# The residual of the out-projection moved from VectorE into TensorE's accumulation

**Trace summary.** The page is one execution under the profiler, slowest core; times in us unless marked ns, Lnnn a source line. Parts: engine busy times, 40 slices in busy tenths (PEclk is TensorE's granted clock), DMA queues, the critical chain, the costliest instruction groups (busy, mean ns, idle before and its releaser), DMA issues.

```text
span 1535.1 us, 18729 instructions
## 1 busy us (share of the span) xinstructions
PE 1490.5 (97%) x7044; PEld 1232.7 (80%) x7044; DVE 1204.4 (78%) x1188; ACT 930.4 (61%) x777; POOL 23.3 (2%) x28
## 2 busy tenths in 40 slices
PE   7999999999999999999999999999999999999994
PEld 7868888888858888888878888878888888888883
DVE  4884644436884798898888899879889889889886
ACT  6442444335533377777767777767777777777773
POOL 1000000000000000000000000000000000000000
PEclk9998999999997999999999999999999999999998
DMA  9432555535332399999989999998999999999990
GB/s 348 171 128 92 190 169 190 192 118 192 111 124 99 109 339 366 372 358 378 347 293 361 379 356 367 377 331 309 373 364 366 369 355 336 369 374 361 360 389 33
DMA packets 171345, 430.46 MB, mean 280 GB/s; under 512 B 6720, under 2 KB 23104, under 8 KB 154992
## 3 DMA queue, kind: packets, MB, share of 16 engines
q1 hardware_dynamic: 170256, 423.22, 76.6%
q0 software_dynamic: 992, 5.93, 1.0%
HBM read 428.08 MB, written 1.05 MB: 280 GB/s over the span
## 4 chain that ended last, share of the span: by engine, by line
PE 90%; DVE 6%; issue 3%; ACT 1%; DMA 0%; DVEq 0%; ACTq 0%; POOLq 0%
PE bank L547 25%; PE bank L549 25%; PE bank L548 25%; PE bank L534 3%; PE bank L823 2%; DVE split L1292 1%; PE bank L902 1%; PE bank L581 1%; PE bank L582 1%; PE bank L583 1%; PE bank L915 1%; DVE work L1682 1%; PE bank L689 1%; DVE x_tok L1283 1%; DVE stats L1275 0%
## 5 line engine op out<-in xcount | busy, mean ns | idle before, releaser
L1292 DVE TENSOR_TENSOR split<-ring,split 128x2048 fp32r<-128x2048 f32 (+1 forms) x397 | 900.3, 2274 | 216.9 <-ACT split L1021 216.3
L1021 ACT CAST split<-ring 128x2048 fp32r<-128x2048 f32 (+1 forms) x397 | 753.1, 1899 | 235.9 <-PE bank L549 235.7
L547 PE MATMUL bank<-split,xs 128*128 128x512 f32 (+3 forms) x1248 | 488.2, 391 | 7.8 <-DVE hs L1569 4.1
L548 PE MATMUL bank<-split,xs 128*128 128x512 f32 (+3 forms) x1248 | 479.9, 385 | 4.2 <-issue 4.2
L549 PE MATMUL bank<-split,xs 128*128 128x512 f32 (+3 forms) x1248 | 480.5, 385 | 0.0
L547 PEld LDWEIGHTS bank<-split,xs 128*128 128x128 f32 x1248 | 237.5, 190 | 53.3 <-issue 5.7
L549 PEld LDWEIGHTS bank<-split,xs 128*128 128x128 f32 x1248 | 236.5, 189 | 50.1 <-issue 4.6
L548 PEld LDWEIGHTS bank<-split,xs 128*128 128x128 f32 x1248 | 236.9, 190 | 41.9
L547 PE MATMUL bank<-split,hs 128*128 128x512 f32 x536 | 209.5, 391 | 1.4 <-DVE hs L1569 1.4
L549 PE MATMUL bank<-split,hs 128*128 128x512 f32 x536 | 208.6, 389 | 0.0
L548 PE MATMUL bank<-split,hs 128*128 128x512 f32 x536 | 208.6, 389 | 0.0
(11 more groups left out here) (204 smaller groups left out, 914.2 us busy)
## 6 DMA issues: line engine op xcount, KB each, us to landing
ring<-moe_gate SPq DMA_DIRECT2D x112, 1024.0 KB, 7.2
ring<-moe_up SPq DMA_DIRECT2D x112, 1024.0 KB, 7.3
ring<-moe_down SPq DMA_DIRECT2D x112, 1024.0 KB, 6.8
ring<-w_in SPq DMA_DIRECT2D x16, 1024.0 KB, 7.9
ring<-ffn_gate SPq DMA_DIRECT2D x11, 1024.0 KB, 5.1
ring<-ffn_up SPq DMA_DIRECT2D x11, 1024.0 KB, 5.0
ring<-ffn_down SPq DMA_DIRECT2D x11, 1024.0 KB, 5.1
ring<-w_out SPq DMA_DIRECT2D x8, 1024.0 KB, 4.9
```

Source lines behind the costliest of these rows:

```text
L547: mm(o, ah, hi[:, kk, cols], start=first and kk == 0, stop=False)
L548: mm(o, ah, lo[:, kk, cols], start=False, stop=False)
L1021: copy(run.parts(i)[0], run.raw(i)[:, 0:k * n].rearrange("p (k n) -> p k n", k=k)).then_inc(hi_ok, 1)
L1292: tt(lo, run.raw(i)[:, 0:k * n].rearrange("p (k n) -> p k n", k=k), hi.bitcast(F32), ALU.subtract).then_inc(lo_ok, 1)
```

**Starting point.**

- time, median of 3 runs: 1530.32 us (1528.57 to 1533.98)
- profiled execution: its own time, its span: 1537.22 us, 1535.1 us
- TensorE (PE) busy: 1490.5 us, 97% of the span
- VectorE (DVE) busy: 1204.4 us, 78%
- ScalarE (ACT) busy: 930.4 us, 61%
- chain of waits, by engine: PE 90%, DVE 6%, issue 3%, ACT 1%

**Computes.**

```python
ALPHA = (2 * DEPTH) ** 0.25        # DEPTH = 2

def layer_norm(x, g, b):
    mu = jnp.mean(xf, -1, keepdims=True)
    var = jnp.mean(jnp.square(xf - mu), -1, keepdims=True)
    y = (xf - mu) * lax.rsqrt(var + LN_EPS) * g + b
...
    mix = jnp.concatenate([ml_out, at_out], -1) @ w_out[l]
    x = layer_norm(ALPHA * x + mix, ln1_g[l], ln1_b[l])
    # then: dense SwiGLU (layer 0) or 8 experts, top 2 (layer 1), residual, second norm
```

**Change tried.** A diagonal matrix with ALPHA on its diagonal joins the constants. For each of the four sums, TensorE first multiplies it with the 512 columns of `x_tok` in plain f32 (start=True), and the products accumulate onto that. VectorE's statistics and its subtraction of the mean read the four banks directly; the addition is gone. The subtraction now works in halves of 512 columns.

```diff
+K_ALPHA = 1953
+K_END = 2081
...
+    t[:, K_ALPHA:K_ALPHA + P] = np.float32(ALPHA) * (p == f)
...
+        alpha = cst[:, K_ALPHA:K_ALPHA + P]
...
                     return product(bank[4 + 2 * t + c][:, :], run, q,
                                    lambda kk: [xs[:, m, 2 * q + kk, t * P:(t + 1) * P] for m in range(2)], 2,
-                                   slice(c * CH, (c + 1) * CH), q == 0, q == 3)
+                                   slice(c * CH, (c + 1) * CH), False, q == 3)
+
+                def residual(t, c):
+
+                    mm(bank[4 + 2 * t + c][:, :], alpha, x_tok[:, t, c * CH:(c + 1) * CH], start=True, stop=False)
...
                 scores(7)
+                pe.wait_ge(xs_lo, XS_MIX[l] + 1)
+                residual(0, 0)
                 values(3)
-                pe.wait_ge(xs_lo, XS_MIX[l] + 1)
                 ml_filler(0, 0)
                 prob_transposes(6)
                 ml_filler(0, 1)
                 values(4)
                 pe.wait_ge(xs_lo, XS_MIX[l] + 2)
+                residual(0, 1)
                 ml_filler(1, 0)
                 prob_transposes(7)
                 ml_filler(1, 1)
...
                 values(7)
+                for c in range(2):
+                    residual(1, c)
                 for q in range(2):
                     for c in range(2):
                         i = projected(1, q, c)
...
-                def residual(t, c):
-                    g = 2 * t + c
-                    if g < 3:
-                        dve.wait_ge(op_mm[l], g + 1)
-                    else:
-                        dve.wait_ge(w_read, out_run(l).count(4))
-                    half = x_tok[:, t, c * CH:(c + 1) * CH]
-                    return stt(half, half, ALPHA, bank[4 + g][:, :], ALU.mult, ALU.add)
-
-                layer_norm(l, 0, x_tok, residual)
+                for t in range(T):
+                    for c in range(2):
+                        g = 2 * t + c
+                        if g < 3:
+                            dve.wait_ge(op_mm[l], g + 1)
+                        else:
+                            dve.wait_ge(w_read, out_run(l).count(4))
+                        s = step(nc.vector.bn_stats(stats[:, t, c, :], bank[4 + g][:, :]))
+                    after(s)
+                    nc.vector.bn_aggr(mv[:, t, :], stats[:, t]).then_inc(var_ok[l], 1)
+                dve.wait_ge(in_ln, 16 * (2 * l + 1))
+                for t in range(T):
+                    r = slice(t, t + 1)
+                    dve.wait_ge(var_ok[l], 3 + t)
+                    rsqrt_finish(l, 2 + t, mv[:, t, 1:2], rs[:, r], nt[:, 0, r], nt[:, 1, r])
+                    for c in range(2):
+                        h = slice(c * CH, (c + 1) * CH)
+                        s = step(stt(x_tok[:, t, h], bank[4 + 2 * t + c][:, :], mv[:, t, 0:1], ln[:, 0, h],
+                                     ALU.subtract, ALU.mult))
+                    after(s)
+                    stt(x_tok[:, t], x_tok[:, t], rs[:, r], ln[:, 1], ALU.mult, ALU.add).then_inc(x_ready, 1)
+                dve.wait_ge(x_ready, (2 * l + 1) * T)
```

More of the change, by code:

```diff
@@ L65 @@
 K_SEL, K_COS, K_SIN, K_EPS = 1408, 1920, 1936, 1952
-K_END = 1953
+K_ALPHA = 1953
+K_END = 2081
 def shape_constants():
```

**Predicted.** TensorE was taken to set the pace through the out-projection; 3.4 us added less 0.5 returned gave 2.9 us per layer, 5.8 for two, trimmed to +5.2 for an earlier clock rise: 1535.5 us, range 1531 to 1539 us.

**Effect.** Slower: a run takes 0.79% more time than it did.

| | before | after |
|---|---|---|
| time, median of 22 runs each | 1534.07 us | 1547.73 us |
| lowest and highest | 1524.62 to 1540.91 us | 1532.40 to 1550.41 us |
| profiled execution: time, span | 1537.22, 1535.1 us | 1541.51, 1539.2 us |
| TensorE busy, share of the span | 1490.5 us, 97% | 1488.2 us, 97% |
| VectorE busy | 1204.4 us, 78% | 1200.6 us, 78% |

The changed kernel takes 1.0079 times the time of before, 95% interval 1.0062 to 1.0096: 12 us slower (0.79% of 1534), between 9.5 and 14.7. The two medians alone lie 13.7 us apart.

The account below looks back on a forecast made before the run.

Parts of the forecast that it names:

- a sum of 5.8: Out-projection and norm: 3.4 us added less 0.5 given back is 2.9 us per layer, 5.8 us for two.
- nothing there would give time back: Behind the norm: no time comes back, since TensorE carries 90% of the chain of waits.
- Added matmuls on TensorE: Out-projection: four f32 matmuls of 512 columns, some 0.85 us each, put 3.4 us per layer on the path.
- Time given back at the norm: Behind the last product: VectorE saves 1.3 us, but fillers hold TensorE, so at most 0.5 us returns.
- A clock that rises earlier: Out-projection's slow stretch: denser work raises the clock up to 4 us earlier, saving up to 2 us per layer; 1532.1 us.

**Why the prediction was wrong.**

The prediction was about 1535.5 us, a slowdown of 5.2 us from a sum of 5.8, in a range of 1531 to 1539. The direction was right. Measured were 1547.7 us against 1534.1, a ratio of 1.0079 or some 12 us, over twice the forecast.

**Main cause, missed.** The sum ended at the norm: it took everything behind it as unchanged, and said only that nothing there would give time back. That step failed. The added instructions push TensorE's loop over the experts of layer 1 28 instructions farther on in its program, and at that place the loop's two jumps back cost 6.0 and 6.4 us of pause in place of 2.9 and 2.7; each also comes with more time at half clock. Measured between the same two steps of VectorE ahead of and behind each jump, that is 4.2 + 4.0 = 8.2 us of the 12. It was shown both ways. With the changed kernel's loop put back to its old place by wider, fewer filler matmuls, the kernel took 1538.4 us; the old kernel with its loop moved to the new place, and no residual on TensorE, took 1544.2 us with pauses of 8.5 and 6.9 us. With 24 instructions more the changed kernel took 1531.1 us, no slower than the kernel before (ratio 0.9982, 0.9961 to 1.0003).

**What TensorE waits for there** is its instructions, as far as the traces show it; no run changed the fetches alone. The profile lists these fetches as a queue of their own; after:

```profile
q8 instruction: 64, 1.05, 0.3%
```

64 packets, 1.05 MB, are 16 KB each, and in straight code one comes about every 250 instructions. The wait at a jump has two parts:

- The jump instruction. It runs while TensorE still works off 3.2 us of matmuls that were issued before it; what is longer shows as a pause. Not taken, it lasted 0.08 us. Taken, it lasted 3.80 and 3.35 us in the kernel before and 5.18 and 4.96 us in the changed one. At the sixteen jumps back of the eight kernels it lasted 3.3 to 3.8 us where one fetch fell into it and 4.9 to 5.4 us where two did. This is the whole of the 2.5 and 2.0 us of pause that the changed kernel has with 8 instructions more ahead of the loop; there the jumps lasted 5.4 and 4.9 us, and no second wait follows.
- A second wait, just ahead of instruction 5325 of the compiled program, in both kernels. Before, that is the 14th matmul of the loop, in the middle of a product, where no data is awaited; TensorE was idle for 1.98 us ahead of it. In the changed kernel it is the weight load of the loop's first matmul, so there is no work in between: TensorE stood from the end of the jump at 771.43 us until 775.49. In both a further fetch had started shortly before TensorE went on: at 777.12 for 779.68 us before, at 773.15 for 775.49 after. At both jumps of the two kernels, and of the old kernel moved to the new place, it was 2.2 to 2.6 us ahead.

The Trainium skill, page "Runtime: NRT & Kernel Launch", section "Instruction fetch mechanics", says that instructions come in 16 KiB blocks of 256, fetched in order, and that a taken branch to a block that isn't held has to fetch it before the engine goes on; the packet size and the fetches at the jumps agree. By that, a loop that begins just ahead of a block's end needs two blocks one after the other with next to no work between. With the changed kernel's loop at the old place the second wait is missing, because the further fetch had started at 774.89 us, 2.8 us before the 14th matmul was due; in the kernel before it was 0.4 us. Why it starts at different times, and why one or two fetches fall into a jump, stays open.

**Added matmuls on TensorE: right.** Forecast were 3.4 us per layer, all on the path. In layer 1 the two that stand together pushed the following products back by 1.7 us, so 0.86 each at the high clock, and the first took 2.07 us at the half clock, as forecast without idle time to take it in. By the two sums below, all four cost 2.4 + 0.9 = 3.3 us.

**Time given back at the norm: mechanism right, size too small.** The prediction took 0.5 us, since the fillers and not VectorE hold TensorE up. The idle times of 0.20 and 0.33 us ahead of the transposes did vanish. But from the start of the last product to the transposes of tile 1 TensorE took 508.78 - 499.86 = 8.92 us before and 506.39 - 498.38 = 8.01 after, 0.9 less; the transposes also run more closely behind the fillers. The stretch of layer 1 as a whole, from the attention's last part to these transposes, grew by 2.4 us, where 2.9 were forecast. What the change costs in time with the loop at an equal place is less sure: with the loop back at its old place the changed kernel was 4.2 us slower by its median, 0.24% (0.03 to 0.44%), but with both kernels' loops at instruction 5357 it was 1.5 us slower by the medians, and the ratios to the kernel before, 0.9966 and 0.9967, don't differ. The forecast of 5.2 lies near the first and isn't shown by the second.

**A clock that rises earlier: not seen.** This was the strongest way to no slowdown. In layer 1 the half clock lasted 17 us before and after, and still covered the first of the added matmuls. That layer 0 had no half clock in the profile after is no gain of the change: with the changed kernel's loop at the old place, layer 0 had its 17 us of half clock again.

**The time it was held against.** The median of before known then was 1530.3 us of 3 runs; 22 runs give 1534.1. That is 3.8 us of the miss in absolute time, and none of it in the ratio: 1.0034 was forecast, 1.0079 measured.

**What to carry to other kernels.**

A change on an engine that runs a long unrolled program with a loop in it also moves that loop in memory; here 8 instructions ahead of it were worth 12 us, more than what the change was about. So look at the engine's pauses, and at the length of the jump instruction, at each jump back before and after, and if they differ, time the change again with harmless instructions added ahead of the loop, and the old kernel with the same shift, before judging it. And where fillers hold an engine until another one is done, shortening the other brings only the idle time behind the fillers, so the fillers have to be cut with it.

**What the hardware showed that was not expected.**

- TensorE's pause at a loop's jump back depended on where the loop's head lies: 0.6 to 0.9 us with the head at instruction 5345 or 5357, 2.0 to 2.9 us at 5293 and 5329, 6.0 to 8.5 us at 5321, with the same instructions in the loop.
- A taken jump back lasted 3.3 to 5.4 us, one not taken 0.08 us, and 3.2 us of issued matmuls hid the first part of it.
- At these jumps the half clock came with every pause of 2 us or more and with none under 1 us: 3.4 us of it with the pauses of 2.0 to 2.9 us, 6.8 us, begun within the pause, with those of 6.0 and 6.4 us, and 10.2 us, begun within the pause too, with those of 8.5 and 6.9 us. A pause thus costs more than its length: 3.1 us more pause cost 4.2 us.
- Executions of one binary differ by some 16 us (1524.6 to 1540.9 for the kernel before, 22 runs). One source is in the clock records: 17 us at half clock in both layers' attention in the profile before, in one layer only in the profile after.
